# The down weights of the routed experts, loaded from GpSimd's queue instead of the sync engine's

## The chip, the cores and the metric

The kernel runs on one core of one Trainium2 chip. The metric is the device time of one execution in microseconds, the median of three runs. In the trace, times count from the first instruction of the profiled execution. PE is TensorE's matmuls, PEld its weight loads, DVE VectorE, ACT ScalarE, POOL GpSimd, SP the sync engine. SP and ACT issue loads from their queues (SPq, ACTq). The granted clock of TensorE is given as a share of its full 2.4 GHz.

## What is computed

One encoder layer for 256 tokens of width 1024 in fp32: a mixer of four branches, then a mixture of experts. The part that matters here:

```
def moe(h, w_router, router_bias, w_e_gate, w_e_up, w_e_down, w_s_gate, w_s_up, w_s_down):
    ...
    def block(inp):
        xb, cb = inp
        hid = jax.nn.silu(jnp.einsum('nd,edh->neh', xb, w_e_gate)) * jnp.einsum('nd,edh->neh', xb, w_e_up)
        hid = hid * cb[..., None].astype(hid.dtype)
        return jnp.einsum('neh,ehd->nd', hid, w_e_down)
    ...
    shared = (jax.nn.silu(xt @ w_s_gate) * (xt @ w_s_up)) @ w_s_down
    return (routed.reshape(n, d) + shared).reshape(b, t, d)
```

There are 64 experts with a hidden width of 256. Each has a gate, an up and a down matrix of 1 MB each, so 3 MB, and every expert is computed, each for the tokens that chose it. One shared expert of the same size is computed for all tokens. The layer ends in a layer norm.

## The kernel before

**The mixer.** Until about 345 us the kernel streams the mixer's weights through three slots of rawL, splits each into a high and a low part (`hi_done`, `lo_done`), and multiplies (`pe_used` counts the slots that TensorE is done with; there are NM of them). Then come the norm ahead of the experts, the router (L848), and the shared expert's gate and up product for one half of the tokens (L851, whose matmuls stand at line 822). L850 waits for both loads of `ws_gu` ahead of it. Behind it in TensorE's program stand the ranks of the tokens (L857 to L863), the first gathers and the sorting of the experts by load, which gives `order`, the list of experts in the order of their work (`order_ready`).

**The experts.** They are worked off in 28 steps (`STEPS`): 22 of two experts with 64 slots each (PAIR), 2 of two experts with 96 and 32 (WIDE), 4 of four experts with 32 each (QUAD). In each step (L939) TensorE multiplies the gathered tokens `xg` by gate and up of both or all four experts, first the half h = 0 of the contraction, then h = 1 (`gate_up`, L919), gathers tokens for later steps (L898), scatters the last step's output (L928), turns the hidden values (L985) and multiplies them by the down matrices (L1003). Between them ScalarE applies SiLU (L1307) and copies, and VectorE multiplies by the weights and copies.

**The buffers.** Four experts fit into SBUF: `gu[k][x][h]` and `dn[k][x]`, k = 0, 1 being the pair of buffers that even and odd steps use, x the expert within it. A QUAD step uses both pairs. A load may be issued once TensorE has read what lay there before: `gu_used[h]` counts steps that have finished half h of `gate_up`, `dn_used` those that have finished the down product. A row of `gu` is 4 KB for each partition and matrix, a row of `dn` 8 KB.

**The queue.** All these loads are issued by the sync engine from one program, in an order written by hand (L471 to L488): gate, up and down of the first pair (`load_fixed(0)`), once the last mixer weight has been split; `ws_gu` of the shared expert; `ws_dn` and the second pair (`load_fixed(1)`), once the last mixer matmul has read its slot; then, from `order_ready` on, for each step a wait for `gu_used[0]`, the loads of half 0, a wait for `gu_used[1]`, the loads of half 1, a wait for `dn_used`, the down loads (L413). `value_load` reads the number of the expert from `order` into a register. The down matrices of the very last step are loaded in two column halves (L424), the second with a semaphore of its own (`last_down`, L999), so that TensorE can start on the first. After that SP loads `ln2b` (L491) and stores the output (L505).

**GpSimd.** It does elementwise work in the mixer and the powers of -0.5 for the norms (L1344): two for the norm ahead of the experts, two for the last one. In between it has nothing to do. It issues no DMA.

Of the kernel before, what the change touches and what calls it, by code (L numbers as in the profile page):

```python
# [19 lines left out]
N_EXPERTS, N_GROUPS, TOPK_GROUPS = 64, 8, 4  # L20
# [17 lines left out]
NM = N_PROJ + N_BR + N_OUT  # L38
CAP = 64
FIXED = 4  # L40
N_WIDE = 2
N_QUAD = 4
N_PAIR = (N_EXPERTS - 2 * N_WIDE - 4 * N_QUAD) // 2
STEPS = N_PAIR + N_WIDE + N_QUAD
# [21 lines left out]
def first_place(q):  # L66

    return 2 * q if q < N_PAIR + N_WIDE else 2 * (N_PAIR + N_WIDE) + 4 * (q - N_PAIR - N_WIDE)
# [108 lines left out]
def build(nc, A, out):  # L177
# [203 lines left out]
    @block.sync  # L381
    def _(sp):
        for t in range(NT):
            sp.dma_start(xin[:, t], A["x"][0, t * P:(t + 1) * P, :]).then_inc(x_landed[t], 16)
        for n in range(NM):
            if n >= 3:
                sp.wait_ge(S["lo_done"], n - 2)
            for o, w, src in mixer_sources(n):
                sp.dma_start(slot_view(n % 3, o, w, src), src).then_inc(raw_landed[n % 3], 16)
            if n == 2:  # L390

                sp.wait_ge(S["h_ready"], NT)
                sp.dma_start(h_spill, h0[:]).then_inc(S["h0_spilled"], 16)
            if n == NM - 1:
                sp.wait_ge(S["h0_spilled"], 16)
                sp.wait_ge(S["mul_ready"], 16)
                sp.dma_start(h0b[:], h_spill).then_inc(S["h0_back"], 16)
                sp.dma_start(wr[:], dram(A["w_router"], 0, [[KD * 64, P], [64, KD], [1, 64]])).then_inc(S["router_landed"], 16)
                sp.dma_start(rbb[:], dram(A["router_bias"], 0, [[0, P], [1, 64]])).then_inc(S["router_landed"], 16)
                sp.dma_start(tri[:], A["c_tri"]).then_inc(S["router_landed"], 16)  # L400
                sp.dma_start(slot_no[:], A["c_slot"]).then_inc(S["router_landed"], 16)
                sp.dma_start(up_ones[:], A["c_up"]).then_inc(S["router_landed"], 16)
                for j, v in enumerate(("ln1_g", "ln1_b")):
                    sp.dma_start(ln1b[:, j], dram(A[v], 0, [[0, P], [1, D]])).then_inc(S["ln1_landed"], 16)

        def load_gate_up(e, k, x, h):

            for j, name in enumerate(("w_e_gate", "w_e_up")):
                src = A[name][0, e].rearrange("a (p h k) c -> p a h (k c)", h=2, k=4)[:, 0, h]
                sp.dma_start(gu[k][x][h][:, j].rearrange("p k c -> p (k c)"), src).then_inc(gu_landed[k][h], 16)  # L410

        def load_down(e, k, x):
            sp.dma_start(dn[k][x][:].rearrange("p j c -> p (j c)"),  # L413
                         A["w_e_down"][0, e].rearrange("a (p j) c -> p (a j c)", j=2)).then_inc(dn_landed[k], 16)

        def expert_at(place):

            at = order[0:1, place:place + 1] if isinstance(place, int) else order[0:1, bass.ds(place, 1)]
            return bass.ds(sp.value_load(at, min_val=0, max_val=N_EXPERTS - 1), 1)

        def load_down_half(e, k, x, half):
            cols = slice(half * 512, (half + 1) * 512)
            src = A["w_e_down"][0, e].rearrange("a (p j) c -> p (a j) c", j=2)[:, :, cols]
            sp.dma_start(dn[k][x][:, :, cols], src).then_inc(S["last_down"] if half else dn_landed[k], 16)  # L424

        def load_pair(q, k, first):

            who = [expert_at(first + x) for x in range(2)]
            for h in range(2):
                sp.wait_ge(gu_used[h], q + (-1))  # L430
                for x in range(2):
                    load_gate_up(who[x], k, x, h)
            sp.wait_ge(S["dn_used"], q + (-1))
            for x in range(2):
                load_down(who[x], k, x)

        def load_quad(q):

            who = [expert_at(first_place(q) + x) for x in range(4)]
            if q == N_PAIR + N_WIDE:  # L440
                for n, k in ((q - 1, q % 2), (q, 1 - q % 2)):
                    for h in range(2):
                        sp.wait_ge(gu_used[h], n)
                        for x in range(2):
                            load_gate_up(who[2 * k + x], k, x, h)
                    sp.wait_ge(S["dn_used"], n)
                    for x in range(2):
                        load_down(who[2 * k + x], k, x)
            else:
                for h in range(2):  # L450
                    sp.wait_ge(gu_used[h], q)
                    for x in range(4):
                        load_gate_up(who[x], x // 2, x % 2, h)
                sp.wait_ge(S["dn_used"], q)
                if q < STEPS - 1:
                    for x in range(4):
                        load_down(who[x], x // 2, x % 2)
                else:
                    for half in range(2):
                        for x in range(4):  # L460
                            load_down_half(who[x], x // 2, x % 2, half)

        def load_fixed(q):
            for h in range(2):
                for x in range(2):
                    load_gate_up(slice(2 * q + x, 2 * q + x + 1), q, x, h)
            for x in range(2):
                load_down(slice(2 * q + x, 2 * q + x + 1), q, x)


        sp.wait_ge(S["lo_done"], NM)  # L471
        load_fixed(0)
        sp.wait_ge(S["br_read"], 12)
        for j, name in enumerate(("w_s_gate", "w_s_up")):
            sp.dma_start(ws_gu[:, j].rearrange("p k c -> p (k c)"),
                         A[name][0].rearrange("(p k) c -> p (k c)", k=KD)).then_inc(S["ws_gu_landed"], 16)
        sp.wait_ge(S["pe_used"], NM)
        sp.dma_start(ws_dn[:].rearrange("p j c -> p (j c)"),
                     A["w_s_down"][0].rearrange("(p j) c -> p (j c)", j=2)).then_inc(S["ws_dn_landed"], 16)
        load_fixed(1)  # L480
        sp.wait_ge(S["order_ready"], 1)
        with sp.Fori(1, N_PAIR // 2) as i:
            for k in range(2):
                load_pair(i * 2 + k, k, i * 4 + 2 * k)
        for q in range(N_PAIR, N_PAIR + N_WIDE):
            load_pair(q, q % 2, first_place(q))
        for q in range(N_PAIR + N_WIDE, STEPS):
            load_quad(q)  # L488
        sp.wait_ge(S["sh_down"], 1)
        for j, v in enumerate(("ln2_g", "ln2_b")):  # L490
            sp.dma_start(ln2b[:, j], dram(A[v], 0, [[0, P], [1, D]])).then_inc(S["ln2_landed"], 16)  # L491

        with if_over(sp):
            with sp.Fori(0, N_EXPERTS) as e:
                sp.wait_ge(S["fb_down"], e + 1)
                who = expert_at(e)
                for j, name in enumerate(("w_e_gate", "w_e_up")):
                    sp.dma_start(fb_gu[:, j].rearrange("p k c -> p (k c)"),
                                 A[name][0, who].rearrange("a (p k) c -> p (a k c)", k=KD)).then_inc(S["fb_landed"], 16)
                sp.dma_start(fb_dn[:].rearrange("p j c -> p (j c)"),  # L500
                             A["w_e_down"][0, who].rearrange("a (p j) c -> p (a j c)", j=2)).then_inc(S["fb_landed"], 16)

        for t in range(NT):
            sp.wait_ge(S["z_ready"], t + 1)
            sp.dma_start(out[0, t * P:(t + 1) * P, :], outb[:, t]).then_inc(S["out_stored"], 16)  # L505
        sp.wait_ge(S["out_stored"], 16 * NT)
        sp.wait_ge(S["h0_spilled"], 16)
# [827 lines left out]
    def _(pool):  # L1335
# [38 lines left out]
        for b in range(1, 4):  # L1374
            for g in range(4):
                pool.wait_ge(S["mul_ready"], 4 * b + g + 1)
                src = mgt[:, g % 2].rearrange("p a t -> p (a t)")
                dst = mg[:, 2 * g:2 * g + 2].rearrange("p a t -> p (a t)")
                nc.gpsimd.tensor_tensor(dst, dst, src, ALU.add).then_inc(S["br_read"], 1)
        for t in range(NT):  # L1380
            power(small[:, 76 + t:77 + t], small[:, 74 + t:75 + t], 1)

        for t in range(NT):
            power(small[:, 76 + t:77 + t], small[:, 74 + t:75 + t], 1)

# [536 lines left out]
```

## Time and profile before

| | |
|---|---|
| Median of 3 runs | 871.18 us (869.59 to 872.08) |
| The profiled execution: its own time / its span | 870.75 us / 868.6 us |
| Mean granted clock of TensorE | 0.965 |
| Busy: PE, DVE, ACT, POOL | 793.2 us (91%), 339.7 us (39%), 245.1 us (28%), 71.9 us (8%) |
| Moved by DMA | 263.27 MB, 303 GB/s over the span |
| Loads of `dn` | 60 of 1024 KB and 8 of 512 KB, all from SP's queue |
| Loads of `gu` | 256 of 512 KB, all from SP's queue |

The span runs from the first to the last instruction; the execution's own time is some 2 us longer. Shares of busy time are an average over stages: in the expert stage, from about 386 us, both PE and the DMA engines are busy nearly all the time, and ahead of it they are not. In windows, the three last columns are the granted clock, the mean share of time in which the 16 DMA engines had a packet (it can exceed 1, as packets overlap) and the rate. In a timeline, what stands in brackets is the idle time of the engine ahead of the row and what ended it. In the list of DMA issues the last number is the median time from issue to landing.

### The profile page before, as it was taken

The page shows a single profiled execution, that of the slowest core. Times are in us where ns is not written, and L with a number is a line of the kernel's source. Part 1 is how long each engine was busy: PE and PEld are TensorE (multiplying, and loading weights), DVE is VectorE, ACT ScalarE, POOL GpSimd, SP SyncE. Part 2 cuts the span into 40 slices and gives each one's busy share as a digit, 9 for nine tenths or more (in the row PEclk, how much of TensorE's full clock was granted, in tenths as well). Part 3 has the DMA queues.
Part 4 walks back from the last instruction along what each step waited for, and adds up shares of the span by engine and source line. Part 5 has one row for each costly group of instructions (what it writes and reads, how often), then busy time and mean ns, then how long its engine had stood idle before and what let it go on. Part 6 is the DMA issues. An engine that isn't in the chain of part 4 may idle for free.

```text
span 868.6 us, 12616 instructions
## 1 busy us (share of the span) xinstructions
PE 793.2 (91%) x4974; PEld 530.6 (61%) x4974; DVE 339.7 (39%) x530; ACT 245.1 (28%) x363; POOL 71.9 (8%) x43
## 2 busy tenths in 40 slices
PE   1999998999999999799999999999999999798663
PEld 1999986999998987554454545455454545343221
DVE  5456848547455675742122222212222221111104
ACT  2345535776553432311111111111111111111000
POOL 1010003001345071000000000000000000000000
PEclk9999998999999999699999999999999999899888
DMA  9974453262424247969999999999999999999994
GB/s 317 289 246 159 143 191 101 97 195 98 144 100 146 82 162 259 418 224 404 415 412 415 412 413 413 413 417 411 414 412 411 413 412 413 385 398 394 416 379 182
DMA packets 77326, 263.27 MB, mean 303 GB/s; under 512 B 11232, under 2 KB 12128, under 8 KB 68832
## 3 DMA queue, kind: packets, MB, share of 16 engines
q1 hardware_dynamic: 71360, 256.53, 77.1%
q10 hardware_dynamic: 5920, 6.08, 2.5%
q8 instruction: 35, 0.57, 0.3%
q14 instruction: 11, 0.09, 0.0%
HBM read 260.48 MB, written 2.10 MB: 302 GB/s over the span
## 4 chain that ended last, share of the span: by engine, by line
PE 77%; DVE 7%; DMA 6%; SPq 4%; ACT 2%; issue 2%; POOL 2%; DVEq 0%; ACTq 0%; POOLq 0%
PE ps L919 21%; PE ps L543 14%; PE ps L1003 10%; PE ps L898 6%; PE ps L928 5%; PE ps L533 4%; DMA gu<-in_w_e_up 3%; PE ps L790 3%; PE ps L809 2%; SPq L410 2%; PE ps L822 2%; SPq L424 2%; PE ps L700 2%; DMA rawL<-in_w_in 2%; DMA dn<-in_w_e_down 1%
## 5 line engine op out<-in xcount | busy, mean ns | idle before, releaser
L919 PE MATMUL ps<-gu,xg 128*64 128x512 f32 (+1 forms) x1088 | 206.4, 627 | 21.7 <-DMA gu<-in_w_e_up 21.7
L919 PEld LDWEIGHTS ps<-gu,xg 128*64 128x64 f32 (+1 forms) x1088 | 64.4, 132 | 158.0 <-issue 154.9
L543 PE MATMUL ps<-aT,whi 128*128 128x256 f32 x800 | 152.6, 289 | 3.9 <-DVE aT L1421 3.9
L543 PEld LDWEIGHTS ps<-aT,whi 128*128 128x128 f32 x800 | 129.2, 196 | 5.6 <-DVE aT L1421 4.3
L1396 DVE TENSOR_TENSOR wlo<-rawL,whi 128x2048 fp32r<-128x2048 f32 x43 | 99.7, 2320 | 55.2 <-ACT whi L1077 55.1
L543 PE MATMUL ps<-aT,wlo 128*128 128x256 f32 x400 | 114.7, 287 | 0.0
L1003 PE MATMUL ps<-dn,hidT 128*64 128x512 f32 (+1 forms) x544 | 102.4, 597 | 4.3 <-DMA dn<-in_w_e_down 3.7
L1847 DVE SCALAR_TENSOR_TENSOR hid<-ps,small,sil 128x256 f32<-128x256 f32 x28 | 13.6, 485 | 211.7 <-ACT sil L1307 211.7
L1077 ACT CAST whi<-rawL 128x2048 fp32r<-128x2048 f32 x43 | 81.8, 1907 | 40.0 <-DMA rawL<-in_w_in 17.4
L543 PEld LDWEIGHTS ps<-aT,wlo 128*128 128x128 f32 x400 | 78.5, 196 | 0.0
L1307 ACT ACTIVATE sil<-ps 128x256 f32<-128x256 f32 x28 | 10.7, 383 | 219.6 <-PE ps L919 219.6
L1835 DVE TENSOR_TENSOR ys<-ps,ys 128x512 fp32r<-128x512 f32 x56 | 38.7, 692 | 84.8 <-ACT ys L1299 84.8
L898 PEld LDWEIGHTS ps<-sel,h1s 128*128 128x128 f32 x448 | 57.1, 191 | 23.0 <-issue 21.2
L898 PE MATMUL ps<-sel,h1s 128*128 128x256 f32 x448 | 67.3, 294 | 1.6 <-DVE sel L1775 1.6
L1003 PEld LDWEIGHTS ps<-dn,hidT 128*64 128x64 f32 (+1 forms) x544 | 29.1, 127 | 56.6 <-issue 50.0
L1299 ACT CAST ys<-ps 128x512 fp32r<-128x512 f32 x56 | 32.8, 585 | 103.5 <-PE ps L1003 103.5
L1344 POOL TENSOR_TENSOR small<-small,pow_c 128x1 f32<-128x1 f32 (+1 forms) x9 | 10.3, 1140 | 610.4 <-DVE small L1884 509.2
L928 PE MATMUL ps<-ys,selT 128*128 128x512 f32 x224 | 56.7, 394 | 0.3 <-DVE ys L1835 0.3
L533 PE MATMUL ps<-whi,aT 128*128 128x512 f32 (+1 forms) x160 | 48.3, 379 | 0.0
L928 PEld LDWEIGHTS ps<-ys,selT 128*128 128x128 f32 x224 | 40.2, 189 | 10.4 <-issue 2.5
L1850 DVE CAST selT<-ps 128x256 fp32r<-128x256 f32 x28 | 11.9, 426 | 61.8 <-PE ps L911 60.6
L533 PEld LDWEIGHTS ps<-whi,aT 128*128 128x128 f32 x160 | 29.8, 193 | 7.1 <-issue 2.0
(255 smaller groups left out, 827.4 us busy)
## 6 DMA issues: line engine op xcount, KB each, us to landing
gu<-in_w_e_gate SPq DMA_DIRECT2D x128, 512.0 KB, 10.2
gu<-in_w_e_up SPq DMA_DIRECT2D x128, 512.0 KB, 11.7
dn<-in_w_e_down SPq DMA_DIRECT2D x60, 1024.0 KB, 10.8
rawL<-in_w_in SPq DMA_DIRECT2D x36, 512.0 KB, 5.7
rawL<-in_w_gate SPq DMA_DIRECT2D x32, 512.0 KB, 4.3
rawL<-in_w_out SPq DMA_DIRECT2D x8, 512.0 KB, 4.4
dn<-in_w_e_down SPq DMA_DIRECT2D x8, 512.0 KB, 13.4
rawL<-in_w_br_diff SPq DMA_DIRECT2D x4, 512.0 KB, 4.0
```

Source lines behind the costliest of these rows:

```text
L410: sp.dma_start(gu[k][x][h][:, j].rearrange("p k c -> p (k c)"), src).then_inc(gu_landed[k][h], 16)
L533: last = mm(ps[:, bank, off:off + width], aT[:, a, 4 * half + k, t * P:(t + 1) * P], wv[w][:, k, c0:c0 + width], start=first, stop=half == ...
L543: last = mm(ps[:, bank, off:off + TOKENS], wv[w][:, k, c0:c0 + P], aT[:, a, 4 * half + k, :], start=first, stop=half == 1 and k == 3 and ( ...
L790: last = mm(ps[:, bank, (dt % 2) * TOKENS:(dt % 2 + 1) * TOKENS], wv[w][:, j, dt * P:(dt + 1) * P], yT[:, a, 2 * c + j, :], start=c != 4 a ...
L898: last = mm(ps[:, bank, k * 2 * P:(k + 1) * 2 * P], h1s[:, a, t, 2 * kk + k, :], sel[:, group, t], start=t == 0 and a == 0, stop=t == NT - ...
L919: last = mm(ps[c:c + w, G_BANK, :].rearrange("p (j c) -> p j c", j=2), xg[r // 2][:, 4 * h + k, (r % 2) * P + c:(r % 2) * P + c + w], gu[x ...
L928: last = mm(ps[:, 2 * t + half, :], selT[:, parity, t], ys[:, a, half * 512:(half + 1) * 512], start=first and a == 0, stop=a == 1, skip_g ...
L1003: down = mm(ps[c:c + w, Y_BANK + half, :], hidT[:, 0, j, c:c + w], dn[x // 2][x % 2][:, j, half * 512:(half + 1) * 512], start=j == 0, sto ...
L1077: nc.scalar.copy(whi[:, n % 3], rawL[:, n % 3]).then_inc(S["hi_done"], 1)
L1299: nc.scalar.copy(ys[:, 0, half * 512:(half + 1) * 512], ps[:, Y_BANK + half, :]).then_inc(S["y_hi"], 1)
L1396: V.tensor_tensor(wlo[:, n % 3], rawL[:, n % 3], whi[:, n % 3].bitcast(F32), ALU.subtract).then_inc(S["lo_done"], 1)
L1835: V.tensor_tensor(ys[:, 1, half * 512:(half + 1) * 512], ps[:, Y_BANK + half, :], ys[:, 0, half * 512:(half + 1) * 512].bitcast(F32), ALU. ...
```

## The change

The loads of `dn` are taken out of SP's program, and GpSimd issues them. The loads of `gu`, `ws_gu`, `ws_dn` and all else stay with SP, in the same order. On GpSimd the first two down loads come after a wait for the last split mixer weight (as on SP), ahead of the two powers of the norm; the next two after these powers and a wait for `pe_used`; then the rest, each step behind a wait for `dn_used` with the same counts as before, and with its own reads of `order`. The last step's down loads are issued in column halves as before. The last two powers follow behind all of them.

```
--- before.py
+++ after.py
@@ on SP @@
-        def load_down(e, k, x):
-            sp.dma_start(dn[k][x][:].rearrange("p j c -> p (j c)"),
-                         A["w_e_down"][0, e].rearrange("a (p j) c -> p (a j c)", j=2)).then_inc(dn_landed[k], 16)
...
-        def load_down_half(e, k, x, half):
-            cols = slice(half * 512, (half + 1) * 512)
-            src = A["w_e_down"][0, e].rearrange("a (p j) c -> p (a j) c", j=2)[:, :, cols]
-            sp.dma_start(dn[k][x][:, :, cols], src).then_inc(S["last_down"] if half else dn_landed[k], 16)
...
-            sp.wait_ge(S["dn_used"], q + (-1))
-            for x in range(2):
-                load_down(who[x], k, x)
...
-                    sp.wait_ge(S["dn_used"], n)
-                    for x in range(2):
-                        load_down(who[2 * k + x], k, x)
...
-                sp.wait_ge(S["dn_used"], q)
-                if q < STEPS - 1:
-                    for x in range(4):
-                        load_down(who[x], x // 2, x % 2)
-                else:
-                    for half in range(2):
-                        for x in range(4):
-                            load_down_half(who[x], x // 2, x % 2, half)
...
-            for x in range(2):
-                load_down(slice(2 * q + x, 2 * q + x + 1), q, x)
@@ on GpSimd, behind the loop over br_read @@
+        pool.wait_ge(S["lo_done"], NM)
+        for x in range(2):
+            pool.dma_start(dn[0][x][:].rearrange("p j c -> p (j c)"),
+                           A["w_e_down"][0, x:x + 1].rearrange("a (p j) c -> p (a j c)", j=2)).then_inc(dn_landed[0], 16)
         for t in range(NT):
             power(small[:, 76 + t:77 + t], small[:, 74 + t:75 + t], 1)
 
+        def load_down(e, k, x):
+            pool.dma_start(dn[k][x][:].rearrange("p j c -> p (j c)"),
+                           A["w_e_down"][0, e].rearrange("a (p j) c -> p (a j c)", j=2)).then_inc(dn_landed[k], 16)
+
+        def load_down_half(e, k, x, half):
+            cols = slice(half * 512, (half + 1) * 512)
+            src = A["w_e_down"][0, e].rearrange("a (p j) c -> p (a j) c", j=2)[:, :, cols]
+            pool.dma_start(dn[k][x][:, :, cols], src).then_inc(S["last_down"] if half else dn_landed[k], 16)
+
+        def expert_at(place):
+
+            at = order[0:1, place:place + 1] if isinstance(place, int) else order[0:1, bass.ds(place, 1)]
+            return bass.ds(pool.value_load(at, min_val=0, max_val=N_EXPERTS - 1), 1)
+
+        def load_pair(q, k, first):
+
+            who = [expert_at(first + x) for x in range(2)]
+            pool.wait_ge(S["dn_used"], q + (-1))
+            for x in range(2):
+                load_down(who[x], k, x)
+
+        def load_quad(q):
+
+            who = [expert_at(first_place(q) + x) for x in range(4)]
+            if q == STEPS - 1:
+                pool.wait_ge(S["dn_used"], q)
+                for half in range(2):
+                    for x in range(4):
+                        load_down_half(who[x], x // 2, x % 2, half)
+                return
+            for n, k in enumerate((q % 2, 1 - q % 2)):
+                pool.wait_ge(S["dn_used"], q - 1 + n if q == N_PAIR + N_WIDE else q)
+                for x in range(2):
+                    load_down(who[2 * k + x], k, x)
+
+        pool.wait_ge(S["pe_used"], NM)
+        for x in range(2):
+            load_down(slice(2 + x, 3 + x), 1, x)
+        pool.wait_ge(S["order_ready"], 1)
+        with pool.Fori(1, N_PAIR // 2) as i:
+            for k in range(2):
+                load_pair(i * 2 + k, k, i * 4 + 2 * k)
+        for q in range(N_PAIR, N_PAIR + N_WIDE):
+            load_pair(q, q % 2, first_place(q))
+        for q in range(N_PAIR + N_WIDE, STEPS):
+            load_quad(q)
         for t in range(NT):
             power(small[:, 76 + t:77 + t], small[:, 74 + t:75 + t], 1)
```

## Rows read from the trace of the kernel before

**Rows 1.** Windows; busy PE, PEld, DVE, ACT, POOL; clock, DMA share, GB/s
```profile
400.00:450.00 50.00, 50.00 (x261) 25.20 (x258) 11.30 (x24) 8.51 (x17) 0.00 (x0) 1.00 1.02 414
650.00:700.00 50.00, 50.00 (x258) 24.20 (x256) 11.66 (x25) 8.71 (x17) 0.00 (x0) 1.00 1.02 412
```

**Rows 2.** The chain that ended last, a steady step: start, us, what
```profile
426.00 6.87 PE ps L919 x32
...
437.52 3.58 PE ps L1003 x16
441.10 4.29 PE ps L919 x19
```

**Rows 3.** Tile gu, issued in 400 to 460, then 640 to 700 us
```profile
DMA to landing us min/median/max: 7.0/9.2/12.8
...
DMA to landing us min/median/max: 9.4/11.9/14.8
```

**Rows 4.** Timeline of SP's queue in a steady step: start, us, line, operation
```profile
410.94 0.81 SPq L413 DMA_DIRECT2D dn<-in_w_e_down  x2
```

**Rows 5.** Timeline of PE in the last steps
```profile
747.76 9.81 PE L919 MATMUL ps<-gu,xg 128*32 128x512 f32 x64 [4.56 <-DMA gu<-in_w_e_up]
...
765.72 7.13 PE L822 MATMUL ps<-ws_gu,h1T 128*128 128x512 f32 x16
...
810.58 5.69 PE L919 MATMUL ps<-gu,xg 128*32 128x512 f32 x32 [4.86 <-DMA gu<-in_w_e_up]
...
853.38 1.92 PE L1003 MATMUL ps<-dn,hidT 128*32 128x512 f32 x16 [2.21 <-DMA dn<-in_w_e_down]
```

**Rows 6.** Tiles xin (loads of SP), then lnb (of ScalarE), 0 to 16 us
```profile
DMA to landing us min/median/max: 5.7/6.9/8.0
...
DMA to landing us min/median/max: 6.0/7.1/8.3
```

**Rows 7.** Timeline of POOL; in brackets the idle time before
```profile
859.54 0.55 POOL L1344 TENSOR_TENSOR small<-small,pow_c 128x1 f32<-128x1 f32 x1 [508.73 <-DVE small L1884]
```

**Rows 8.** Timeline of SP's queue in the last steps
```profile
743.26 0.81 SPq L413 DMA_DIRECT2D dn<-in_w_e_down  x2
754.34 0.33 SPq L410 DMA_DIRECT2D gu<-in_w_e_gate  x1
...
785.78 0.34 SPq L410 DMA_DIRECT2D gu<-in_w_e_gate  x1
...
797.27 3.64 SPq L413 DMA_DIRECT2D dn<-in_w_e_down  x4
...
826.57 16.51 SPq L424 DMA_DIRECT2D dn<-in_w_e_down  x8
```

**Rows 9.** DMA issues: tile, count, KB each, us to landing
```profile
ws_gu<-in_w_s_up SPq DMA_DIRECT2D x1, 1024.0 KB, 19.3
```

**Rows 10.** Timeline of SP's queue, 342 to 364 us
```profile
343.38 0.64 SPq L475 DMA_DIRECT2D ws_gu<-in_w_s_up  x1
...
360.24 3.07 SPq L413 DMA_DIRECT2D dn<-in_w_e_down  x2
```

**Rows 11.** The chain that ended last, 357 to 374 us
```profile
364.19 8.68 PE ps L822 x16
372.88 0.17 PE ps L857 x2
```

**Rows 12.** Windows of 4 us, columns as in rows 1
```profile
364.00:368.00 4.00, 4.00 (x7) 1.69 (x8) 3.77 (x24) 1.56 (x2) 0.00 (x0) 0.55 1.02 409
368.00:372.00 4.00, 4.00 (x11) 1.85 (x10) 3.39 (x17) 0.00 (x0) 0.00 (x0) 1.00 1.03 408
380.00:384.00 4.00, 4.00 (x27) 2.23 (x28) 2.85 (x10) 0.30 (x2) 0.00 (x0) 1.00 0.02 4
752.00:756.00 4.00, 4.00 (x36) 1.27 (x32) 0.00 (x0) 0.00 (x0) 0.00 (x0) 0.83 0.80 313
```

**Rows 13.** The tile gu, loads issued in 735 to 738 us
```profile
DMA to landing us min/median/max: 12.0/13.3/16.1
```

## The prediction

> **What bounds the kernel now.** I read the page first, then stretches of time, the chain of work that ended last, and the issues and landings of the loads. Up to about 386 us the chain is TensorE and VectorE work; the experts fill the rest. There each pair of experts brings 6 x 1024 x 1024 bytes = 6.29 MB, and both columns of the windows are full: PE is busy 50 of 50 us, the DMA share is 1.02 at 412 to 414 GB/s [rows 1]. Which of the two leads? The chain runs through PE without a gap, and one step is 441.10 - 426.00 = 15.10 us [rows 2], a demand of 416.6 GB/s, just over what the DMA gives. So the backlog of loads must grow slowly, and it does: the median time from issue to landing of a gate or up load goes from 9.2 us around 430 us to 11.9 us around 670 us [rows 3]. No wait shows, because a buffer is refilled two steps ahead: the down load issued at 410.94 [rows 4] is wanted by the L1003 of 437.52 [rows 2], 26.6 us later. From 747 us on, four experts make a step (12.58 MB, 30.5 us at 412), PE has less work than the DMA, and it waits for gate and up loads, 4.56 us ahead of 747.76 and 4.86 us ahead of 810.58 [rows 5]. The kernel's end is thus set by three things: when the expert loads get going, the rate, and what PE must still do behind the last bytes.
>
> **What the change moves.** 68 issues (60 of 1 MB, 8 of 0.5 MB) leave SP's queue for POOL's; no byte, buffer or matmul is added or removed. Today all expert loads stand in one line: a down load waits behind the gate and up loads issued before it, and vice versa. Afterwards two queues share the same 16 engines. How they share is the question. The nearest rows are the first loads of the kernel: two of 512 KB on SP's queue and two of 512 KB on ScalarE's, issued side by side, land after 5.7 and 8.0 us, and after 6.0 and 8.3 us [rows 6]. The queues advance together; neither waits for the other. Those rows were all 4 KB long. A row of a down matrix is 8 KB for one partition against 4 KB for gate and up: if the queues take turns by bytes, a down load gets one half, if by rows, two thirds.
>
> **Issue itself.** SP needs 0.81 us for two down loads in the steady state [rows 4]. POOL has no DMA in this trace; the bounds are 0.4 us each, as on SP, and ten times that, 4 us each. POOL does nothing for the 508.7 us that end at 859.54, so from 350.8 on [rows 7], and a step gives it 15.1 us for two, so both ends are hidden; value_load of the expert's number stands ahead of the wait on dn_used and is hidden too. If POOL's issue took 7.5 us each, that cover would be gone. In the last step 8 issues at 2 us, the middle, are 16 us, about the 16.5 us that SP spends on them [rows 8]. Cost 0. VectorE works 11.3 us of 50 in 24 pieces there, 0.5 us each [rows 1], so even a down load that had to wait for one would lose nothing of its 26 us. The Trainium skill, "SBUF — State Buffer", section "SBUF: two separate sides", speaks against such a move: GpSimd's writing of descriptors and some VectorE operations need the same port and lock each other out. By that rule the norm, on the chain while POOL issues dn[1] at about 351, could stand still for an issue or two, and the sum below would be some 0.4 to 0.8 us higher, 881. The trace shows no such issue, so that stays out of the sum. In the steady state a down load that overtakes 2.1 MB delays the gate and up loads in flight by at most 2.1 MB / 413 GB/s = 5.1 us: a landing of 14.8 us at worst [rows 3] becomes 20, still under 26. Cost 0.
>
> **Term 1, the shared expert's load.** The second shared gate/up load is issued at 343.38 and lands 19.3 us later, at 362.7 [rows 9, 10]; L822 starts at 364.19 with only 1.5 us to spare and is on the chain, as L857 follows at once [rows 11]. Today dn[1] is issued behind it, at 360.24 [rows 10]. On POOL dn[1] follows the second power, which ends at 350.8 [rows 7], so about 352 its bytes flow beside the queue that still holds the shared load. At any share from one half to two thirds all of dn[1] (7.6 to 10.2 us) overlaps the rest of that line or outlives it only slightly, so the shared load lands 5.1 us later, 367.8, and L822 starts 3.6 us late. The DMA can't use this time: all buffers are full and it stands idle until PE frees one (0.02 at 380 to 384 us) [rows 12]. So the whole saturated stretch shifts: **+3.6 us**. dn[0] moves ahead a little, but competes with gu[0], which isn't wanted until the router is done.
>
> **Term 2, the clock there.** The granted clock is 0.55 in 364 to 368 us, mostly the lower level of 1.2 GHz, and 1.00, 2.4 GHz, in 368 to 372 [rows 12]. L822 takes 8.7 us [rows 11], and the same 16 matmuls 7.13 at 765.72 [rows 5]. With PE idle 3.6 us more, the rise could come as before (L822 wholly at full clock, -1.6) or come after it (2 x 7.1 = 14.2 us, +5.5). I take **+0.5** and keep the ends.
>
> **Term 3, the first step of four.** dn of step 24 is issued at 743.26 [rows 8], while the second half of its gate and up loads is still coming (first half landed at 747.76 [rows 5]; second: issued up to 736.6, up to 16.1 us [rows 13], 752.7). The 5.1 us of down bytes now go between. First half: 3.0 us of it left when the down bytes begin, at half share +3.0, at a third +5. Step 24 frees its first gate/up half 3 to 5 us later than 754.34 [rows 8], and nothing is left to load meanwhile: the dip to 0.80 at 752 to 756 [rows 12] becomes a hole. **+4.0 us**. At the next release, 785.78 [rows 8], the same overtaking keeps the queue full about 5 us longer, so no second hole.
>
> **Term 4, the end.** dn of step 26 is issued at 797.27 [rows 8] and will pass the gate and up loads of 26, whose second half may land 10 us later than 810.58 [rows 5]. That delays releases, but the first half of step 27 (4.2 MB, 10 us) is queued by then. In step 27 today gate and up are wholly ahead of the down halves (826.57 [rows 8]), and behind the last bytes only the 1.92 us of matmuls at 853.38 remain, with the norm [rows 5]. Side by side, the last gate/up bytes come late instead, with their matmul, SiLU, transposes and copy before the down product. The down halves have 2 KB rows, so gate and up get up to two thirds and finish first (0); at half share they finish about 3.5 us too late. I take **+1.0**.
>
> **The rate of a mix.** The trace has no stretch of 8 KB and 4 KB rows from two queues. With a share of 1.02 on one queue [rows 1] little is left to fill, so I take 0, and 1% either way over some 470 us of saturation as my bounds: -4.7 to +4.7.
>
> **Sum:** 3.6 + 0.5 + 4.0 + 1.0 = +9.1 us on the profiled 870.75 us, 879.9; the median of the three runs is 871.18, 0.4 above it, so **880 us**.
>
> **Rivals.**
> A, faster: packets from two queues fill the engines better. For: 8 KB rows and 4 KB rows alternate, and SP's issue is often held back (16.5 us in the last step). Against: the share is already 1.02. A 2% better rate can win only the backlog that steady steps build (2.7 us) and 2% of the 120 us from 735: 2.4 us; PE's 15.10 us per step holds the rest. With terms 1 and 3 absent because POOL's loads came in later, 871.2 - 5 = 866. It decides only where the rate gains over 1% and the overtaking costs under 2 us.
> B, no change: the Trainium skill, "DMA: Bandwidth & Descriptors", "Issuing engines are not separate DMA queues", says loads of all issuers interleave on the same engines and only issue time is saved. As a mechanism here: if dn[1] is served after SP's line (or POOL is slow enough that its bytes start after 360), term 1 is gone, and if term 3 is as small, 871. The landings side by side [rows 6] speak against it.
> C, much slower: POOL-fed packets lower the rate by 1.5% over 470 us, +7, on top: 887. Nothing here shows such packets, so it stays open.
>
> **How the numbers follow.** A measurement tells 0.3% (2.6 us) from nothing. Forecast, one or both of terms 1 and 3: 0.54. C: 0.16. B: 0.13. A: 0.17. Faster 0.17, same 0.13, slower 0.70. The range takes in the bounds of terms 2 and 4, C, and part of A: 867 to 890. The forecast's own range is 874 to 886.
>
> **What would show it.** Term 1: PE's L822 waits for ws_gu and starts near 368; DMA idle around 380 ends nearer 390. Term 3: PE's wait ahead of step 24 grows from 4.56 to some 8 us, and the DMA share falls well below 0.8 after 752. Term 4: L919 in the last step ends less than 5 us before the last L1003. Down loads land sooner, gate and up later, in every step; steps stay at 15.10 us. Wrong if gate/up landings don't lengthen when a down load starts, or if POOL's issues fill its idle time.

## The result

The changed kernel takes 883.0 us in the median (882.06 to 883.52, 4 runs), the kernel before 871.63 us (4 runs): a ratio of 1.0127, with a 95% interval of 1.0111 to 1.0144. It is 11.4 us slower; 9.1 were forecast. The whole interval lies above 1.003, so the slowdown is clear of what a measurement can't tell from nothing. The profiled execution took 883.46 us with a span of 881.2, against 870.75 and 868.6.

The page of the changed kernel shows what moved: a new queue, q0, carries the 67 MB of down weights, and POOL has 60 + 8 issues, 58 of them in one group with a mean of 529 ns.

```profile
span 881.2 us, 12930 instructions
...
PE 795.8 (90%) x4974; PEld 531.4 (60%) x4974; DVE 339.7 (39%) x530; ACT 245.3 (28%) x363; POOL 109.6 (12%) x112
...
q1 hardware_dynamic: 60544, 189.42, 57.4%
q0 software_dynamic: 9792, 67.11, 18.5%
...
L1363 POOL DMA_DIRECT2D dn<-in_w_e_down x58 | 30.7, 529 | 429.0 <-PE ps L978 427.2
```

PE is busy 2.6 us longer than before, so 10.0 of the 12.6 us of longer span are waiting. The timeline of PE shows where. The lines have new numbers: L797 is the shared expert's gate and up product (L822 before), L894 that of the routed experts (L919), L978 the down product (L1003).

```profile
367.45 8.98 PE L797 MATMUL ps<-ws_gu,h1T 128*128 128x512 f32 x16 [3.12 <-DMA ws_gu<-in_w_s_up]
...
751.50 6.30 PE L894 MATMUL ps<-gu,xg 128*32 128x512 f32 x32 [4.74 <-DMA gu<-in_w_e_up]
761.50 6.42 PE L894 MATMUL ps<-gu,xg 128*32 128x512 f32 x32 [3.70 <-DMA gu<-in_w_e_up]
...
792.29 7.07 PE L894 MATMUL ps<-gu,xg 128*32 128x512 f32 x64
...
831.42 5.60 PE L894 MATMUL ps<-gu,xg 128*32 128x512 f32 x32 [15.29 <-DMA gu<-in_w_e_up]
...
855.40 5.34 PE L894 MATMUL ps<-gu,xg 128*32 128x512 f32 x32 [4.38 <-DMA gu<-in_w_e_up]
...
865.96 1.92 PE L978 MATMUL ps<-dn,hidT 128*32 128x512 f32 x16 [0.23 <-DMA dn<-in_w_e_down]
```

Read against [rows 5, 11], the delay grows in steps. The shared expert starts 367.45 - 364.19 = 3.3 us late; its product takes 0.3 us more, so +3.6. The first half of step 24 is 751.50 - 747.76 = 3.7 us late, no more than that. Then there is a wait of 3.70 us between its halves that was not there before, and the 64 matmuls of the two halves take 6.30 + 6.42 = 12.72 us instead of 9.81, 2.9 more. The granted clock was 1.00 from 756 us on before; now it falls once more with the second wait, to 0.54 in 760 to 764 us, near the lower level of 1.2 GHz. The next step starts at 792.29 where it started at 781.94, +10.3. The last down product is at 865.96 instead of 853.38, +12.6. So about 3.6 us come from the front, 6.7 from step 24 (3.7 waiting, 2.9 clock), 2.3 from behind it. Two more lines of the kernel before, beside [rows 5]:

```profile
781.94 7.07 PE L919 MATMUL ps<-gu,xg 128*32 128x512 f32 x64
...
842.54 3.64 PE L919 MATMUL ps<-gu,xg 128*32 128x512 f32 x32 [2.15 <-DMA gu<-in_w_e_up]
```

The chain that ended last now runs through the load of ws_gu, as it did not before:

```profile
341.63 25.78 DMA ws_gu<-in_w_s_up
...
367.45 8.98 PE ps L797 x16
```

It is issued 1.8 us earlier than in [rows 10] and still lands 4.7 us later, since POOL issues dn[1] in between:

```profile
350.90 1.10 POOL L1363 DMA_DIRECT2D dn<-in_w_e_down  x2
...
747.43 1.11 POOL L1363 DMA_DIRECT2D dn<-in_w_e_down  x2 [13.96 <-PE ps L978]
...
844.65 5.67 POOL L1369 DMA_DIRECT2D dn<-in_w_e_down  x8 [34.12 <-PE ps L978]
```

The windows (columns as in [rows 1]) show the DMA engines with nothing to do behind step 24, at the release of its first half and again one step later, when everything was loaded and PE had only begun step 25:

```profile
756.00:760.00 4.00, 1.80 (x12) 0.22 (x4) 0.00 (x0) 0.00 (x0) 0.00 (x0) 0.89 0.71 279
760.00:764.00 4.00, 2.50 (x12) 0.68 (x16) 0.00 (x0) 0.00 (x0) 0.00 (x0) 0.54 0.97 347
...
788.00:792.00 4.00, 4.00 (x11) 1.61 (x9) 0.00 (x0) 0.00 (x0) 0.00 (x0) 1.00 0.80 328
792.00:796.00 4.00, 4.00 (x37) 1.20 (x40) 0.00 (x0) 0.00 (x0) 0.00 (x0) 1.00 0.00 0
```

And the steady stretch is as it was, apart from the issues on POOL (compare [rows 1]):

```profile
400.00:450.00 50.00, 50.00 (x258) 24.20 (x256) 11.52 (x24) 7.56 (x15) 4.23 (x8) 1.00 1.02 413
650.00:700.00 50.00, 50.00 (x264) 25.64 (x264) 12.19 (x28) 8.20 (x17) 3.17 (x6) 1.00 1.02 412
```

### The profile page after: what moved, and what is told of

Read it like the earlier page. It is cut to its first block, busy times and chain, and to the rows that moved or that the text cites. A ratio compares the mean times of both kernels' runs of the same rounds, so it can differ in the third digit from the quotient of the medians.

```text
span 881.2 us, 12930 instructions
## 1 busy us (share of the span) xinstructions
PE 795.8 (90%) x4974; PEld 531.4 (60%) x4974; DVE 339.7 (39%) x530; ACT 245.3 (28%) x363; POOL 109.6 (12%) x112
## 4 chain that ended last, share of the span: by engine, by line
PE 74%; DMA 12%; DVE 6%; ACT 2%; issue 2%; SPq 2%; POOL 2%; POOLq 0%; DVEq 0%; ACTq 0%
PE ps L894 21%; PE ps L518 14%; PE ps L978 10%; PE ps L873 6%; DMA gu<-in_w_e_up 5%; PE ps L903 5%; PE ps L508 4%; DMA ws_gu<-in_w_s_up 3%; PE ps L765 3%; DMA dn<-in_w_e_down 2%; PE ps L797 2%; SPq L410 2%; PE ps L675 2%; DVE wlo L1421 2%; DMA rawL<-in_w_in 1%
## 5 line engine op out<-in xcount | busy, mean ns | idle before, releaser
L894 PE MATMUL ps<-gu,xg 128*64 128x512 f32 (+1 forms) x1088 | 208.9, 636 | 31.3 <-DMA gu<-in_w_e_up 31.3
L894 PEld LDWEIGHTS ps<-gu,xg 128*64 128x64 f32 (+1 forms) x1088 | 65.0, 134 | 169.1 <-issue 163.8
L978 PE MATMUL ps<-dn,hidT 128*64 128x512 f32 (+1 forms) x544 | 102.4, 597 | 1.3 <-ACT hidT L1286 1.1
L1363 POOL DMA_DIRECT2D dn<-in_w_e_down x58 | 30.7, 529 | 429.0 <-PE ps L978 427.2
L978 PEld LDWEIGHTS ps<-dn,hidT 128*64 128x64 f32 (+1 forms) x544 | 29.1, 127 | 53.7 <-issue 49.1
L1875 DVE CAST selT<-ps 128x256 fp32r<-128x256 f32 x28 | 11.9, 425 | 61.8 <-PE ps L886 60.6
L373 POOL TENSOR_TENSOR accS<-accS,tmpS 128x1024 f32<-128x1024 f32 x7 | 30.1, 4295 | 41.3 <-DVE tmpS L1609 41.3
## 6 DMA issues: line engine op xcount, KB each, us to landing
gu<-in_w_e_gate SPq DMA_DIRECT2D x128, 512.0 KB, 10.3
```

The source lines that it names most:

```text
L373: nc.gpsimd.tensor_tensor(accS[:].rearrange("p a x h i -> p (a x h i)"), accS[:].rearrange("p a x h i -> p (a x h i)"), tmpS[:].rearrange( ...
L894: last = mm(ps[c:c + w, G_BANK, :].rearrange("p (j c) -> p j c", j=2), xg[r // 2][:, 4 * h + k, (r % 2) * P + c:(r % 2) * P + c + w], gu[x ...
L978: down = mm(ps[c:c + w, Y_BANK + half, :], hidT[:, 0, j, c:c + w], dn[x // 2][x % 2][:, j, half * 512:(half + 1) * 512], start=j == 0, sto ...
L1363: pool.dma_start(dn[k][x][:].rearrange("p j c -> p (j c)"), A["w_e_down"][0, e].rearrange("a (p j) c -> p (a j c)", j=2)).then_inc(dn_land ...
```

## The experiments

The theory: what costs time is that down loads on a queue of their own pass gate, up and shared loads that are wanted first (overtaking). The rival: loads fed by GpSimd are worse in themselves. The ratios below are to the kernel before, measured on the same chip, with their intervals.

**The parts of the change, one at a time.** In these kernels PE waits for POOL's loads on semaphores of their own (`dn_pool`), so that both queues can serve dn. The diffs are to the changed kernel, cut to GpSimd's part and PE's wait; the loads taken from GpSimd stand in SP's program as they did before.

Only the steady steps, 2 to 23:

```
-        pool.wait_ge(S["lo_done"], NM)
...
-        pool.wait_ge(S["pe_used"], NM)
-        for x in range(2):
-            load_down(slice(2 + x, 3 + x), 1, x)
...
-        for q in range(N_PAIR + N_WIDE, STEPS):
-            load_quad(q)
+                    pe.wait_ge(dn_pool[k], (n + (-1)) * 32)
```

> Only the down loads of steps 2 to 23 come from GpSimd (44 of 1 MB); those of the first two steps and of the four-expert steps stay with SP in its old order. Overtaking theory: in these steps a load has 26 us and uses up to 20, so nothing is lost: 871.6 us, 1.000, steps of 15.10 us. Rival (lower rate): two thirds of the down loads are there, so about two thirds of the 11.4 us, +7: 879.

Measured: 0.9999 (0.9986 to 1.0012). 44 of the 64 MB come from POOL and nothing is lost. This settles the rival for these steps: at most 0.12% of the kernel's time, 1.0 us, where it asked for 7.

Only the first two steps:

```
-        pool.wait_ge(S["order_ready"], 1)
-        with pool.Fori(1, N_PAIR // 2) as i:
-            for k in range(2):
-                load_pair(i * 2 + k, k, i * 4 + 2 * k)
-        for q in range(N_PAIR, N_PAIR + N_WIDE):
-            load_pair(q, q % 2, first_place(q))
-        for q in range(N_PAIR + N_WIDE, STEPS):
-            load_quad(q)
...
+                if isinstance(q, int) and q < 2:
+                    pe.wait_ge(dn_pool[k], 32)
```

> Only the down loads of the first two steps come from GpSimd (4 of 1 MB). Overtaking theory: the shared expert's load lands late and all behind it moves: +3.5, 875.1 us, 1.004, with the DMA engines idle until 3.5 us later. Rival (lower rate): 4 of 64 MB, +0.7: 872.3.

Measured: 1.0043 (1.0022 to 1.0064), 3.7 us, and PE waits for ws_gu:

```profile
367.58 9.58 PE L821 MATMUL ps<-ws_gu,h1T 128*128 128x512 f32 x16 [2.37 <-DMA ws_gu<-in_w_s_up]
```

Only the last four steps:

```
-        pool.wait_ge(S["lo_done"], NM)
...
-        for x in range(2):
-            load_down(slice(2 + x, 3 + x), 1, x)
...
-        with pool.Fori(1, N_PAIR // 2) as i:
-            for k in range(2):
-                load_pair(i * 2 + k, k, i * 4 + 2 * k)
-        for q in range(N_PAIR, N_PAIR + N_WIDE):
-            load_pair(q, q % 2, first_place(q))
...
+                    pe.wait_ge(dn_pool[k], (n - 12) * 32)
```

> Only the down loads of the last four steps (of four experts each) come from GpSimd. Overtaking theory: the second half of step 24's gate and up loads lands late as in the changed kernel (6.8 us) and the end costs another 2.2: +9, 880.6 us, 1.010. Rival (lower rate): a quarter of the down bytes, +3: 874.5.

Measured: 1.0114 (1.0092 to 1.0135). In its trace the last down product is at 862.30, 8.9 us behind [rows 5]; in the changed kernel it is 3.7 us later still, the front's share. So in these two executions the front adds up with the rest. By the ratios that is not shown: 1.0043 and 1.0114 would make 1.0157, the changed kernel has 1.0127, and the intervals are too wide to tell.

**Undoing the front, in two ways.** First, POOL waits for the shared expert's loads:

```
         pool.wait_ge(S["pe_used"], NM)
+        pool.wait_ge(S["ws_gu_landed"], 32)
         for x in range(2):
             load_down(slice(2 + x, 3 + x), 1, x)
```

> The changed kernel, but GpSimd waits for both loads of ws_gu before it issues the down loads of the second pair. Overtaking theory: those 2.1 MB no longer pass the shared expert's load, so its matmuls start at 364 again instead of 367.4 and everything behind moves by 3.5 us: 879.5 us, 1.009 of the kernel before. Rival (loads fed by GpSimd lower the rate of the engines, wherever they are): nothing gained, 883.

Measured: 880.36 us, 1.0112 (1.0095 to 1.0130). The wait for ws_gu is gone and L797 starts at 365.04 instead of 367.45. That is 2.6 us less than the changed kernel's 883.0, but by the ratios it is 1.3 us less, and the two intervals overlap, so alone this run is no proof. The second way:

```
+        sp.wait_ge(S["br_read"], 12)
+        for j, name in enumerate(("w_s_gate", "w_s_up")):
...
         sp.wait_ge(S["lo_done"], NM)
         load_fixed(0)
-        sp.wait_ge(S["br_read"], 12)
-        for j, name in enumerate(("w_s_gate", "w_s_up")):
...
```

> The changed kernel with the two loads of ws_gu issued ahead of the first pair's gate and up loads instead of behind them: another way to undo the front. Overtaking theory: the shared expert's load has landed by 350, its matmuls start at 364.2, everything behind moves 3 to 3.5 us earlier: 879.5 to 880, 1.009 to 1.010. Rival (the front is late for another reason, GpSimd's issues or the norm): 883.

Measured: 879.55 us, 1.0092 (1.0067 to 1.0116), L797 at 364.17, without a wait. The time is as expected, 3.0 us less by the ratios, though here too the intervals still touch. POOL's down loads were issued as in the changed kernel here, so neither its issues nor the norm are what delayed the front.

**The last four steps, taken apart.** Only step 24 from POOL (the loads of steps 0 to 23 are taken out of POOL's program too):

```
...
-        for q in range(N_PAIR + N_WIDE, STEPS):
-            load_quad(q)
+        load_quad(24)
```

> Only the four down loads of step 24 come from GpSimd. If the 6.8 us that the second half of step 24 comes late set the end, as the idle DMA engines behind it suggest: +6, 877.4, 1.007. If the later steps' overtaking would have cost the same anyway (holding step 24 back won only 1 us), it still shows here alone, as nothing later overtakes; a result near 871.4 would mean that step 24's delay is absorbed by slack in front of the later waits.

Measured: 1.0076 (1.0051 to 1.0101), 6.6 us. PE's timeline has the wait between the halves, and the window behind it an idle DMA, though no later load overtakes:

```profile
757.81 6.32 PE L917 MATMUL ps<-gu,xg 128*32 128x512 f32 x32 [3.78 <-DMA gu<-in_w_e_up]
```

```profile
784.00:788.00 4.00, 4.00 (x11) 1.71 (x9) 0.00 (x0) 0.00 (x0) 0.00 (x0) 1.00 0.83 344
788.00:792.00 4.00, 4.00 (x38) 1.11 (x40) 0.00 (x0) 0.00 (x0) 0.00 (x0) 1.00 0.02 8
```

Only the last step, 27 (POOL's loads of steps 0 to 26 are taken out):

```
...
-        for q in range(N_PAIR + N_WIDE, STEPS):
-            load_quad(q)
+        load_quad(27)
```

> Only the eight down half loads of the last step come from GpSimd. Overtaking theory: they pass the last gate/up bytes, which land some 5 us later than 842.5, and TensorE, SiLU, transposes and both down halves follow behind them: +2 to +4, 873.5 to 875.5. If gate and up get two thirds of the engines there, as the 2 KB rows would give them, +0 to +1.

Measured: 1.0094 (1.0066 to 1.0122), 8.2 us: twice what was expected. (One of the six executions took 2757.2 us. No trace of it was kept, its cause is open, and the ratio is of the other five.) The trace says why the cost is so large. All eight down halves were issued at 828.71 and the last gate/up half landed only when nearly all of them had:

```profile
832.87 5.66 PE L916 MATMUL ps<-gu,xg 128*32 128x512 f32 x32 [4.95 <-DMA gu<-in_w_e_up]
...
853.27 5.70 PE L916 MATMUL ps<-gu,xg 128*32 128x512 f32 x32 [11.11 <-DMA gu<-in_w_e_up]
...
862.05 3.64 PE L1005 MATMUL ps<-dn,hidT 128*32 128x512 f32 x32 [0.55 <-ACT hidT L1313]
```

It started at 842.54 before, so 10.7 us later. 1.8 of these are older than the down halves, as the first half is at 832.87 instead of 831.07 before; 8.9 are theirs. The down product then finds its weights there and has no wait for them.

Why 8.9? The expectation had counted on rows of 2 KB, but the packets of POOL's queue (q0) are larger:

```profile
q0 software_dynamic: 1152, 4.19, 1.2%
...
L1392 POOL DMA_DIRECT2D dn<-in_w_e_down x8: 722/724/897, 828.7 to 833.9; - x8
...
DMA to landing us min/median/max: 7.5/15.4/22.0
```

Of the 1152 packets 128 hold 4 bytes each and 1024 hold 4 KB, both rows of a partition in one. The first of them moves at 832.89, when nearly all 4.2 MB of the second gate/up half are still to come, and from then on the two queues share evenly: in 836 to 848 us the trace has 583 packets of 4 KB from POOL's queue and 582 from SP's. At half of some 400 GB/s the 4.2 MB end at 853.9; they were multiplied from 853.27 on.

The two parts, 6.6 and 8.2, don't add up to the 9.9 of all four steps together. A reading that fits, and that the next run bears out: where step 24 is late, the DMA engines run dry at 788, the last gate and up loads meet an emptier queue, and less is left in front of them for the down halves to delay.

Now the changed kernel with the down loads of step 24's second pair held back; `gu_first` is a new semaphore, counted up by the first two of that pair's four loads of the second half, and PE waits for it as well:

```
             for n, k in enumerate((q % 2, 1 - q % 2)):
                 pool.wait_ge(S["dn_used"], q - 1 + n if q == N_PAIR + N_WIDE else q)
+                if q == N_PAIR + N_WIDE and n == 1:
+                    pool.wait_ge(S["gu_first"], 32)
```

> The changed kernel, but GpSimd holds back the down loads of step 24's second pair until the first two of the four loads of that pair's second gate/up half have landed. Overtaking theory: PE's wait of 3.7 us between the halves of step 24 goes, and with it most of the 6.8 us that the changed kernel loses there; the loads come a few us late instead and may cost 1 to 2 of it: 877 to 878, 1.007. If a later step sets the end on its own (the 15 us wait in step 26), nothing is gained: 883.

Measured: 881.76 us, 1.0121 (1.0103 to 1.0140). A miss, and a telling one:

```profile
785.48 3.64 PE L894 MATMUL ps<-gu,xg 128*32 128x512 f32 x32
...
853.29 6.61 PE L894 MATMUL ps<-gu,xg 128*32 128x512 f32 x32 [9.07 <-DMA gu<-in_w_e_up]
...
862.98 3.64 PE L981 MATMUL ps<-dn,hidT 128*32 128x512 f32 x32 [0.55 <-ACT hidT L1289]
```

Step 25 starts 6.8 us earlier than in the changed kernel, the whole of the delay is gone; and yet the last gate/up half is multiplied only 2.1 us earlier (853.29 against 855.40). The end then is set by the last step's own overtaking, as in the run before. The DMA engines finish some 7 us earlier than in the changed kernel and PE has everything still ahead of it:

```profile
856.00:860.00 4.00, 4.00 (x25) 0.81 (x18) 0.00 (x0) 0.02 (x1) 0.00 (x0) 0.58 0.26 101
860.00:864.00 4.00, 3.45 (x24) 2.39 (x28) 0.91 (x2) 0.74 (x2) 0.00 (x0) 1.00 0.02 4
```

So the down loads of steps 25 to 27 are held back too:

```
+                elif q > N_PAIR + N_WIDE and n == 0:
+                    pool.wait_ge(gu_landed[0][1], (q - 11) * 64)
```

> As the run before, and in steps 25 to 27 the down loads are held back until half of that step's second gate/up half has landed. Overtaking theory: all of the loss in the four-expert steps goes but for small gaps; what is left is the front: 875 to 876, 1.004. Rival (lower rate of loads fed by GpSimd): 883 less little.

Measured: 878.93 us, 1.0085 (1.0069 to 1.0101): 4.1 us less than the changed kernel, not the 7 to 8 expected. And with dn[1] behind ws_gu as well:

> As the run before, and the down loads of the second pair wait for ws_gu. All down loads still come from GpSimd, but nothing that matters is overtaken any more. Overtaking theory: as the kernel before, 871.3 to 872.5, 1.000 to 1.001. Rival (something in GpSimd's loads themselves costs time): the part that stays above 872.5 is its share.

Measured: 876.13 us, 1.0053 (1.0037 to 1.0069). The front's 3 us are gone once more, but 4.6 us stay. One thing that had been left in SP's program is ln2b, 1 MB for the last norm. In the kernel before its issue comes behind the down halves:

```profile
843.13 0.59 SPq L491 DMA_DIRECT2D ln2b<-in_ln_g  x1
```

With these gone from SP's queue it is issued ahead of them, here at 829.24 (in the changed kernel at 841.27, where the down halves are issued from 844.65 on):

```profile
829.24 1.08 SPq L466 DMA_DIRECT2D ln2b<-in_ln_g  x1
830.37 1.07 SPq L466 DMA_DIRECT2D ln2b<-in_ln_b  x1
```

Loaded by POOL behind them:

```
-        sp.wait_ge(S["sh_down"], 1)
-        for j, v in enumerate(("ln2_g", "ln2_b")):
...
         for q in range(N_PAIR + N_WIDE, STEPS):
             load_quad(q)
+        pool.wait_ge(S["sh_down"], 1)
+        for j, v in enumerate(("ln2_g", "ln2_b")):
+            pool.dma_start(ln2b[:, j], dram(A[v], 0, [[0, P], [1, D]])).then_inc(S["ln2_landed"], 16)
```

> The kernel with all holds (1.0053 of the kernel before), and ln2b, 1 MB, is loaded by GpSimd behind the last down halves instead of by SP, where it went ahead of them. If that 1 MB in front of the last down bytes is part of what is left, 2.5 us less: 873.6, 1.003. If not, 1.005 as before, and the rest is gaps and gate/up loads passing held-back down loads.

Measured: 873.2 us, 1.0020 (1.0004 to 1.0036), the 2.5 us expected and some more. All down loads come from GpSimd in this kernel. What remains, 0.2%, has its likely place in these windows: the down loads of step 24, held back, leave the engines idle for 0.25 and 0.63 of two windows of 4 us, 3.5 us, where the kernel before shows 0.8 us in [rows 12].

```profile
748.00:752.00 4.00, 1.56 (x8) 0.46 (x12) 0.00 (x0) 0.00 (x0) 0.00 (x0) 0.51 0.75 303
752.00:756.00 4.00, 4.00 (x28) 1.18 (x24) 0.00 (x0) 0.00 (x0) 1.06 (x2) 0.64 0.37 98
```

**How two queues share.** Down loads with rows of 4 KB:

```
-            pool.dma_start(dn[k][x][:].rearrange("p j c -> p (j c)"),
-                           A["w_e_down"][0, e].rearrange("a (p j) c -> p (a j c)", j=2)).then_inc(dn_landed[k], 16)
+            for j in range(2):
+                pool.dma_start(dn[k][x][:, j], A["w_e_down"][0, e].rearrange("a (p j) c -> p j (a c)", j=2)[:, j]).then_inc(dn_landed[k], 16)
```

> The changed kernel, but each down load is issued as two loads with rows of 4 KB instead of one with rows of 8 KB (the last step's halves stay). If the queues take turns by rows, a down load's share falls from two thirds to one half and the down loads of the steady steps land later: from 8.9 to about 10.5 us in the median, gate and up a little sooner; the time stays near 883, as the same bytes are still overtaken before the last row of a half. If they take turns by bytes, landings stay as they are. Twice the issues on GpSimd, 2.2 us a step, are hidden.

Measured: 888.75 us, 1.0207 (1.0181 to 1.0233). The time was a miss: with 4 KB rows alone and twice as many down loads the engines move less, and the steady steps, which need 416.6 GB/s, build up a backlog; PE waits 11.11 us ahead of step 24.

```profile
400.00:450.00 50.00, 50.00 (x258) 24.20 (x256) 11.51 (x24) 8.02 (x16) 8.48 (x16) 1.00 1.02 406
650.00:700.00 50.00, 50.00 (x264) 25.83 (x264) 12.20 (x28) 8.00 (x17) 6.36 (x12) 1.00 1.03 409
```

The issues of one step's down loads (the last two figures before the dash are the starts of the first and the last issue) and their landings, first in the changed kernel (two loads), then here (four):

```profile
L1363 POOL DMA_DIRECT2D dn<-in_w_e_down x2: 527/527/527, 671.8 to 672.4; - x2
...
DMA to landing us min/median/max: 8.2/9.8/11.4
```

```profile
L1364 POOL DMA_DIRECT2D dn<-in_w_e_down x4: 530/530/530, 672.3 to 674.0; - x4
...
DMA to landing us min/median/max: 6.9/9.9/12.8
```

The first load issued lands first, the last one last. From the first issue to the last landing that is 12.0 us (672.4 + 11.4 - 671.8) against 14.5 (674.0 + 12.8 - 672.3). The same 2.1 MB need 7.6 us at two thirds of 412 GB/s and 10.3 us at half of 409, 2.6 us more; 2.5 were measured. The spacing of the landings gives the shares themselves. In the changed kernel the second MB lands 3.8 us behind the first, 276 GB/s, 0.67 of 412. Here each 512 KB lands 2.5 us behind the one ahead of it, 206 GB/s, 0.50 of 409. The steps from 491, 551 and 612 us on show the same to 0.1 or 0.2 us. So turns by bytes are excluded, and the two queues move equal numbers of packets, one row each in these loads. Whether they change after each packet or after each load stays open, as every one of these loads has 128 packets. The median from issue to landing, which the expectation named, hides this, as the four loads are issued one after the other: it stayed near 9.9.

## Why the prediction was right, and where it was not

**The bound, and the steady steps.** As predicted: steps of 15.10 us, a rate of 412 to 414 GB/s, and no cost of the 44 down loads there, 0.9999 in the run of its own. The rate of a mix was taken as unchanged, and is. A gate or up load that took 14.8 us at worst was to take 20, and that is what the slowest took in the changed kernel (issued in 640 to 700 us):

```profile
DMA to landing us min/median/max: 9.4/11.8/19.6
```

The median did not move (11.9 in [rows 3]), so not every gate and up load came later, as I had written.

**Issue.** POOL needs 0.53 us for each down load and 5.67 for the last eight, inside the bounds and hidden. The Trainium skill, "SBUF — State Buffer", "SBUF: two separate sides", has GpSimd and VectorE hold each other up; no run here shows such a cost: POOL's issues in steady steps all take 0.53 us, and PE's transposes behind the norm start at 351.90 and 354.42, 0.13 us later than before.

**Term 1, +3.6.** Measured 3.3 from the trace, 3.7 in the run of it alone. The share did not matter, as said.

**Term 2, +0.5.** L797 takes 8.98 us against 8.68: +0.3. In the run of the front alone it was 9.58, +0.9.

**Term 3, +4.0.** The place was right, the size and the way were not: 6.7 in the changed kernel, 6.6 alone. PE's wait ahead of the step was to grow to some 8 us and is 4.74. I had the first half of step 24's gate and up loads come 3 to 5 us late. It came no later than the front explains, since the down loads, issued at 747.43, moved their first packet only at 751.18, and PE started on that half at 751.50. So the hole at its release hardly grew either, to a DMA share of 0.71 in one window of 4 us, from 0.80. It was the second half that came late, where the prediction's own numbers put it (752.7 + 5.1 for the down bytes + 3.6 for the front = 761.4; 761.50 measured), and PE had to wait for it, 3.7 us, and then ran both halves near the lower clock, 2.9 us; the sum has no term for either. I had looked only at the release of the first half. And "no second hole" is wrong: the step after starts so late that the queue runs dry at 791 and stays so until 796.

**Term 4, +1.0.** 2.3 in the changed kernel. The estimate that gate and up get two thirds of the engines beside 2 KB rows failed: the down halves move in packets of 4 KB and take half. The 3.5 us that I had for half share were too few as well: in the run of step 27 alone nearly the whole second half was still to come, and it lost 8.9 us. In the changed kernel the late step 24 hides most of that. ln2b I had not looked at; its cost showed only once the holds had removed the larger ones.

**The sum.** 9.1 against 11.4 us. The terms of the four-expert steps are also no sum: 6.6 and 8.2 alone, 9.9 together. In the traces, whose executions lie 12.7 apart, terms 3 and 4 were 4.0 too small and terms 1 and 2 0.5 too large.

**The rivals.** A (better filling) has no support, as the share and rate are the same. B (no overtaking): the Trainium skill, "DMA: Bandwidth & Descriptors", "Issuing engines are not separate DMA queues", is borne out as far as the rate goes, 412 to 414 GB/s with one queue or two; what it says of interleaving is just what cost the time here, because the order of landing changed. C (a lower rate) is excluded for the steady steps to within 0.12% of the kernel's time; for the last four steps, the 0.2% left with all holds (0.36% at the end of its interval) bound it. That this rest is all gaps is only argued.

## What to carry to other kernels

Where loads are limited by the DMA engines and issued in the order of need, one queue is a schedule. Here a second queue moved no byte faster; it let its loads pass the others, and each pass cost time where the passed load had no slack. So list the slack of every load in flight at the moment when the new queue issues: 26 us in a steady step here, 1.5 us for ws_gu, none where PE already waits. Losses of this kind hid each other here: with the first removed, the next one appeared. So price each part alone and all together before trusting a sum.

## What had not been expected of the hardware

Two queues that shared the DMA engines moved equal numbers of packets, so the share followed from the size of the packets: beside the 4 KB packets of gate and up, down loads in packets of 8 KB got 276 of 412 GB/s (0.67), in packets of 4 KB 206 of 409 (0.50). And a packet was not always a row: the last step's down halves, with rows of 2 KB, moved in packets of 4 KB and got half (583 packets against 582 in 12 us). Whoever splits the engines by row length should count the packets of the queue first.

Where the engines were full, a load of GpSimd began to move some 3.8 us after its issue: issued at 747.43, 671.81 and 350.90 in the changed kernel, the first packets moved at 751.18, 675.57 and 354.71. Where they were nearly idle, in the kernel with all holds and ln2b on POOL, it was 1.25 us (753.46 and 754.71). Step 24's first half, which landed within such a time, was not overtaken.

The row length may show in the rate too, even where all engines are busy: 406 to 409 GB/s with 4 KB rows throughout, 412 to 414 with a third of the bytes in 8 KB rows, and the kernel with 4 KB rows throughout came out at 1.0207 instead of 1.0127. That run also issued twice as many down loads, so it is not shown that the rows alone did it. Each ratio is to the kernel before on the same chip.
